# Three orders of work in a four-layer diffusion trunk: retention heads, the gate stage's end, layer 2's gate modulations

## The diff under test

It makes five moves, and leaves the arithmetic as it was. (1) In a retention head's first segments the key transposes of the same step come ahead of the scores, and ScalarE's first two state copies come behind the keys of that step. (2) The gate stage's last four channel tiles are done block by block, and the output projection waits for tiles 12 to 15 one at a time. (3) The last head's last `zt` and `z` move from ahead of the tail into it. (4) Layer 2's modulation groups 16 to 23 (its gates) are loaded and made in layer 2's first stage. (5) On the DMA queue the last head's output weights (`WO3`) come behind the last two pieces of the previous head's.

```diff
+        GATES = [(ct, bi) for ct in range(12) for bi in BI] + [(ct, bi) for bi in BI for ct in range(12, 16)]
...
-            return [(0, ot) for ot in range(16, 24) if l == 0] + [(l + 1, ot) for ot in range(24) if l < 3]
+            return [(l, ot) for ot in range(16, 24) if l % 2 == 0] + [(l + 1, ot) for ot in range(24 if l % 2 == 0 else 16) if l < 3]
...
# TensorE
-            def tail(l, out):
+            def tail(l, out, last_zt=None):
                 for i, (ft, bi) in enumerate(STEPS):
                     out(ft, bi)
                     if i >= 3:
                         rms_sum(l + 1, *STEPS[i - 3])
+                    if i == 4 and last_zt is not None:
+                        last_zt()
...
-                for ct in range(16):
-                    for bi, (t0, n) in enumerate(BLKS):
+                for ct, bi in GATES:
+                    t0, n = BLKS[bi]
...
             def conv_o(l, ft, bi):
...
+                q.wait_ge(dve_done, ("z", l, 12, bi))
+                for c in range(15):
+                    if c > 12:
+                        q.wait_ge(dve_done, ("z", l, c, bi))
+                    e.matmul(by_phase(po, bi), lhsT=wv[:, c, :], rhs=conv_out(c, bi), start=(c == 0), stop=False)
                 q.wait_ge(dve_done, ("z", l, 15, bi))
-                for c in range(15):
-                    e.matmul(by_phase(po, bi), lhsT=wv[:, c, :], rhs=conv_out(c, bi), start=(c == 0), stop=False)
...
+                        for r in SEGK[s]:
+                            ret_kt(l, h, r)
                         ret_sc(l, h, SEGS[s])
                         ret_kv(l, h, 0, s)
                         ret_kv(l, h, 1, SEGB[s])
-                        for r in SEGK[s]:
-                            ret_kt(l, h, r)
...
                         if h == H - 1:
-                            mod_drain(2)
-                mod_drain(4)
-                ret_zt(l, H - 1, 4)
-                tail(l, lambda ft, bi: ret_out(l, H - 1, ft, bi))
+                            mod_drain(1)
+                mod_drain(1)
+                tail(l, lambda ft, bi: ret_out(l, H - 1, ft, bi), lambda: ret_zt(l, H - 1, 4))
...
# ScalarE, retention head
                     ret_ks(l, h, 0)
                     ret_ks(l, h, 3)
-                    ret_state(l, h, 0, 0)
-                    ret_state(l, h, 1, 3)
                     for s in range(NSEG):
                         ret_gate(l, h, 2 * s)
                         ret_gate(l, h, 2 * s + 1)
...
                         for r in SEGK[s]:
                             ret_ks(l, h, r)
+                        if s == 0:
+                            ret_state(l, h, 0, 0)
+                            ret_state(l, h, 1, 3)
...
# DMA issue of a retention layer
                 mod_drain(14)
+                for c in (2, 3):
+                    ret_wo(l, j, 2, c)
+                    mod_drain(1)
                 q.wait_ge(pe_done, ("sc", l, 3, 4))
                 q.wait_ge(dve_done, ("qs", l, 3, 2))
                 e.dma_start(out=WO3.rearrange("p c n -> p (c n)"), in_=rwout_d[j, 3], max_dma_last_dim=4096).then_inc(*wo3_in.mark(l))
-                for c in (2, 3):
-                    ret_wo(l, j, 2, c)
-                    mod_drain(2)
                 mod_drain(6)
```

## The computation

```python
def conv_mixer(h, w_in, dw, dw_b, ln_g, ln_b, w_out):
    a, b, g = jnp.split(h @ w_in, 3, axis=-1)
    u = a * jax.nn.sigmoid(b)
    u = lax.conv_general_dilated(u, dw[:, None, :].astype(u.dtype), ...) + dw_b
    u = jax.nn.silu(layer_norm(u, ln_g, ln_b))
    return (u * jax.nn.silu(g)) @ w_out

def retention_scan(q, k, v, log_gamma, s0):          # per head, chunks of 128
    scores = jnp.einsum('bnihk,bnjhk->bnhij', qc, kc) * decay_in
    o_in = jnp.einsum('bnhij,bnjhv->bnihv', scores, vc)
    kv = jnp.einsum('bnjhk,jh,bnjhv->bnhkv', kc, w_k, vc)
    s_fin, s_prev = lax.scan(lambda s, kv_n: (g_chunk * s + kv_n, s), s0, kv)
    o_x = jnp.einsum('bnihk,ih,bnhkv->bnihv', qc, w_q, s_prev)
    return o_in + o_x, s_fin

for i in range(DEPTH):
    sh, sc, gt = adaln(cond, ada_w[i], ada_b[i])     # silu(cond) @ w + b
    h = rms_norm(x, norm_g[i]) * (1.0 + sc) + sh
    # retention_mixer: scan forward and backward, add, head_norm, * silu(g), @ w_out
    x = x + gt * (conv_mixer(h, ...) if i % 2 == 0 else retention_mixer(h, ...))
```

## The kernel as it stood

| | |
|---|---|
| time, median of 3 runs | 1780.66 us (1779.41 to 1794.25) |
| profiled execution | 1778.53 us |
| span of the profile (slowest core; cores 1762.0 to 1777.0) | 1777.0 us |
| TensorE busy | 1606.9 us (90%) |
| VectorE busy | 1026.4 us (58%) |
| ScalarE busy | 837.9 us (47%) |
| share of TensorE in the chain that ended last | 69% |

### One profiled run, no edit

The page is one execution under the profiler, slowest core; times in us unless marked ns, Lnnn a source line. Parts: engine busy times, 40 slices in busy tenths (PEclk is TensorE's granted clock), DMA queues, the critical chain, the costliest instruction groups (busy, mean ns, idle before and its releaser), DMA issues.

```text
span 1777.0 us, 29335 instructions; the slowest of 8 cores (1762.0 to 1777.0 us)
## 1 busy us (share of the span) xinstructions
PE 1606.9 (90%) x9496; PEld 855.5 (48%) x9496; DVE 1026.4 (58%) x1878; ACT 837.9 (47%) x1601; POOL 169.5 (10%) x285
## 2 busy tenths in 40 slices
PE   1799999979999899998778999999899999989995
PEld 0356655444544444454434565545355444444442
DVE  1555544892546565664675464559536566656586
ACT  1622224673555636346372222267634753564644
POOL 3011110110000100001210111011000000010000
PEclk8899999999999999999989999999899999999998
DMA  9668775554044553527834676347500735274143
GB/s 205 117 107 141 132 135 97 82 86 99 1 86 128 100 138 59 127 68 165 153 52 73 121 136 120 78 84 118 120 1 8 187 56 140 62 143 107 48 108 119
DMA packets 134596, 182.45 MB, mean 103 GB/s; under 512 B 16048, under 2 KB 63152, under 8 KB 133936
## 3 DMA queue, kind: packets, MB, share of 16 engines
q0 software_dynamic: 58656, 92.29, 35.1%
q1 hardware_dynamic: 75792, 88.28, 15.6%
HBM read 203.32 MB, written 47.19 MB: 141 GB/s over the span
## 4 chain that ended last, share of the span: by engine, by line
PE 69%; DVE 9%; DMA 8%; ACT 6%; issue 5%; SPq 2%; DVEq 0%; POOL 0%; ACTq 0%; POOLq 0%
PE ps L433 13%; PE ps L517 11%; PE ps L497 8%; PE ps L444 7%; PE ps L508 6%; PE ps L593 5%; DMA ADA<-rwout 3%; DVE TF L1098 3%; PE ps L568 3%; DMA XT<-xT 2%; DVE AR L1043 2%; PE ps L434 2%; PE ps L594 2%; PE ps L518 2%; PE ps L554 1%
## 5 line engine op out<-in xcount | busy, mean ns | idle before, releaser
L517 PE MATMUL ps<-WB,HT 128*128 128x512 bf16 x1120 | 281.5, 393 | 6.0 <-ACT AR L883 4.6
L433 PE MATMUL ps<-HT,WA 128*128 128x512 bf16 (+1 forms) x1260 | 260.2, 349 | 12.2 <-ACT HT L693 6.5
L1048 DVE SCALAR_TENSOR_TENSOR XT<-ps,MOD,XT 128x512 f32<-128x512 f32 (+1 forms) x240 | 152.2, 658 | 173.6 <-PE ps L594 82.7
L433 PEld LDWEIGHTS ps<-HT,WA 128*128 128x128 bf16 x1260 | 122.4, 99 | 120.3 <-issue 20.2
L517 PEld LDWEIGHTS ps<-WB,HT 128*128 128x128 bf16 x1120 | 111.2, 101 | 143.7 <-issue 26.1
L1003 DVE TENSOR_TENSOR WB<-ps,FST 128x512 bf16<-128x512 f32 (+1 forms) x96 | 57.6, 602 | 191.7 <-ACT FST L709 188.6
L444 PE MATMUL ps<-AR 128*128 128x320 bf16 x1024 | 162.8, 303 | 6.1 <-DMA AR<-WB 6.1
L989 DVE TENSOR_TENSOR AR<-ID,ARF 128x1152 bf16<-128x1152 bf16 x128 | 164.8, 1352 | 2.2 <-PE ps L446 0.5
L497 PE MATMUL ps<-AR 128*128 128x512 bf16 (+1 forms) x720 | 143.0, 352 | 17.4 <-DVE AR L1043 17.4
L709 ACT ACTIVATE FST<-ps 128x512 f32<-128x512 f32 (+1 forms) x96 | 50.4, 526 | 225.6 <-PE ps L434 217.6
L487 PE MATMUL ps<-HT,WA 128*128 128x512 bf16 (+1 forms) x672 | 136.5, 343 | 2.3 <-ACT TB L777 0.9
(11 more groups left out here) (194 smaller groups left out, 2629.4 us busy)
## 6 DMA issues: line engine op xcount, KB each, us to landing
st<-FST SPq DMA_DIRECT2D x160, 256.0 KB, 3.0
WA<-cwin POOLq DMA_DIRECT2D x92, 256.0 KB, 5.3
WB<-rwvg POOLq DMA_DIRECT2D x16, 1024.0 KB, 12.4
AR<-WB SPq DMA_DIRECT2D x256, 45.0 KB, 4.2
AR<-cwout POOLq DMA_DIRECT2D x16, 512.0 KB, 7.7
WA<-rwqk POOLq DMA_DIRECT2D x32, 256.0 KB, 6.5
FST<-ext SPq DMA_DIRECT2D x16, 512.0 KB, 4.8
ADA<-adaw POOLq DMA_DIRECT2D x28, 256.0 KB, 5.9
```

The costliest lines, as they stand in the source:

```text
L433: e.matmul(pa[:, :n], lhsT=w[:, kt, :], rhs=HT[:, kt, t0:t0 + n], start=(kt == 0), stop=False)
L517: e.matmul(pv[:], lhsT=HT[:, kt, t * 128:(t + 1) * 128], rhs=wv[:, kt, :], start=(kt == 0), stop=False)
L1048: e.scalar_tensor_tensor(out=XT[:, ft, t0:t0 + n], in0=pbank(key)[:, :n], scalar=MODS[l][:, 16 + ft, cond_of(bi):cond_of(bi) + 1], in1=XT[ ...
```

## Forecast, written ahead of the run

The prediction took TensorE to bound the kernel, busy for nearly all of the span. Its terms, 20 (heads) + 10 (gate stage) + 14 (loads) + 2 (last z) - 4 (later states) = 42 us, gave 1738 us, range 1718 to 1764.

## Timing with the edit

Change in run time: -1.2%.

| | before | after |
|---|---|---|
| median | 1780.04 us (1777.26 to 1794.25) | 1758.36 us (1757.09 to 1759.49) |
| ratio, 95% interval | | 0.9876 (0.9835 to 0.9918) |
| spans of the cores | 1762.0 to 1777.0 us | 1744.8 to 1756.3 us |

The account below looks back on a forecast made before the run.

Parts of the forecast that it names:

- loads and modulations: Layer 1: reordered output weights remove most of a 7.5 us wait, a third less modulation most of 7.1; about 14 us.
- heads' orders, less the later states: Retention heads: 16 us from the order, 4 us where the clock stays up, less some 4 us for later states.
- gate stage by token blocks: Convolution layers' output projection: first block ready when the gates end; net 5 us a layer, 10 us.
- last z inside the tail: Retention layers' tail: moving the last head's last z into it is worth 2 us.
- ScalarE's late square: Convolution projection: ScalarE's first square ends 19 us after the gates, the fourth group after 14; some 5 us of waiting return.
- The 2.5 us a head: Every retention head: TensorE waits about 2.5 us, 19.9 us in eight heads, where key transposes need a late-freed PSUM bank.
- the late states: Retention heads: later state copies give back some 4 us; at the strongest, banks come free late in all heads, giving 1785 us.
- the moved groups: Layer 2: the eight modulation groups moved there cost the same as before.

## Review

### Why the prediction was half right

The forecast was 1738 us, 42 us faster, with 1718 to 1764 us as its range; measured were 1758.36 us, 21.7 us faster. The direction and the range held, the size came to half. Of its four gains the loads' came in full and the heads' in part, the gate stage's did not come at all, and the last z's was a loss. The main cause of the measured gain is in the loads and the heads: the loads and modulations moved alone brought the kernel to 0.9913 of its time (0.9896 to 0.9929) and made the stages 14.0 us shorter (10.0 in layer 1's heads, 5.4 in its tail, less 1.4 in layer 2), and the heads' orders alone to 0.9941 (0.9912 to 0.997), with 7.2 us in layer 3. The main cause of the missing half, in the gate stage and the last z, is the PSUM bank that the next product claims: it still held what ScalarE had yet to read.

| term | predicted | measured, by stages |
|---|---|---|
| heads' orders, less the later states | 20 - 4 = 16 us | 7.2 us in layer 3; 0.5 to 4.1 in layer 1 |
| gate stage by token blocks | 10 us | 0 us (6.5 us with other banks) |
| loads and modulations | 14 us | 14.0 us alone |
| last z inside the tail | 2 us | 7.1 us lost |

**The gate stage is where the largest step failed.** The prediction said that with the last tiles ordered by token blocks the first block is ready when the gates end, and so the projection can start. The first half was true: that block's last tile was multiplied at 393.76 us, the gates ended at 394.3. But the projection began at 403.41, 0.36 us after ScalarE had read the last gate tile out of the bank that the projection claimed first. Before the change that bank had been about as late, and the operand hardly earlier: it was ready 1.2 us ahead of the product in layer 0 and 0.15 us ahead in layer 2. The profile had named VectorE's multiply as the releaser; the prediction took the name and did not follow the claim, so it missed the second wait that ended within about 1 us of the first. With the ring begun at another bank, and nothing else altered, the gap fell from 9.4 to 1.2 us in layer 0 and from 8.4 to 1.2 in layer 2. The rest of the step was right in kind: ScalarE's late square brought back a wait of 4.34 us where 5 had been forecast. But the next group then ran 1.7 us longer at a lower clock, which was not in the sum, and 6.5 us were left for the two layers where 10 had been summed. (The sum's own terms, 8.7 us of waiting and 2.5 of clock less 5, make 6.2 us a layer and not the 5 that it entered.)

The Trainium skill, Perfetto Trace Analysis, section Optimizing Tensor Performance, advises that independent matmul groups rotate through different PSUM banks, so that one group's evacuation overlaps the next one's matmuls. This kernel does so, and the trace adds a condition: a ring that is entered at the newest bank overlaps nothing (9.4 us), and the same ring entered at the oldest nearly everything (1.2 us).

**The last z had the wrong sign for a like reason.** The prediction put the move at 2 us gained and gave no working for it; what the move can take away is a wait of 2.9 us ahead of layer 3's tail. But there the tail's first projection claimed the bank of the transposes before, which ScalarE empties after scaling the last outputs: it waited 4.5 us, and the waits at the first squares grew by 1.6 us in each layer. Putting the move back shortened layer 3's tail by 5.1 us and layer 1's by 2.0; keeping it and changing only the banks shortened them by 4.8 and 0.6.

**The heads were right in kind.** The 2.5 us a head were a mean: the six heads that follow another had waited 2.96 us each, the first heads of the layers 0.7 and 1.5 us. The wait did move to the key-value products, in smaller pieces, and the late states cost little: TensorE waited 1.5 us in all for a state update. In layer 3, 7.2 us came of the 8 that half of 16 would be. In layer 1 the orders alone gave nothing (400.3 and 400.6 us): TensorE came sooner to the previous head's output weights and waited longer for them, 10.8 us instead of 7.4 as the median of the cores. On top of the moved loads the orders gave 4.1 us there (390.3 to 386.2); other kernels with the same code in that stage took 387.4 to 389.8, so it may be as little as 0.5. Part went to the weights again: that wait was 0 to 1.4 us a core with the loads moved alone, and is 1.6 to 4.3 us in the changed kernel. The step that failed is adding two gains in one layer of which one waits for the other.

**The loads were right**, 14.0 us for 14, though partly by luck: layer 1 gave 15.4 us, and the moved groups made layer 2's first stage 1.4 us longer when they were moved alone, a cost for which the sum had no term.

The terms' sum with 4.1 us for layer 1's heads is 18.2 us; the stage medians together fell by 20.0 us. The 2 us between are within what layer 1's heads vary between kernels of the same code (386.2 to 389.8 us).

### What to carry to other kernels

A product that starts late may wait for its operand or for its PSUM bank, and the two can end together; before reordering the operands, follow the claim and see which tile the bank holds. When a stage with one ring hands over to a stage with another, enter the second ring at the bank that is emptied first. And where a load and an order of work both hold one stage, price them together: the earlier work may only wait longer for the load.

### What was unexpected of the hardware

In layer 3's heads TensorE was idle almost as long after the change as before it: 377.30 - 362.67 = 14.6 us against 384.80 - 368.42 = 16.4 us. Most of the gain is in its busy time, 5.7 us less for the same matmuls, and the granted clock of that stretch rose from 0.97 to 1.00. The head starts show where. The first two rows are the start of layer 3's second head before the change; the other two are after it, in layer 3's second head and in layer 1's.

```profile
1466.78 0.22 PE L532 MATMUL ps<-IDB,AR 128*128 128x128 bf16 x1 [2.96 <-ACT AR L832]
1468.73 3.15 PE L517 MATMUL ps<-WB,HT 128*128 128x512 bf16 x7 [0.92 <-ACT AR L883]
...
1449.80 1.67 PE L524 MATMUL ps<-WB,HT 128*128 128x512 bf16 x7 [0.86 <-ACT AR L890]
...
605.70 3.15 PE L524 MATMUL ps<-WB,HT 128*128 128x512 bf16 x7 [0.86 <-ACT AR L890]
```

Before, behind waits of 0.43, 2.96 and 0.92 us, the next value product took 3.15 us instead of 1.67. It was slow in the same way at all 48 such starts (the three later heads of two layers, on eight cores). After, the waits are of 0.40, 1.32 and 0.86 us with products between. The product kept its 1.67 us in layer 3's second head, at a granted clock of 1.00, and took 3.15 us behind the same waits in layer 1's, where the clock from 601 to 607 us was 0.87. Of the 32 starts with these three waits it kept its time in 21 and was slow in 11. So waits in shorter pieces kept the clock often and not always; and as their sum is shorter too, 2.6 us for some 4.3, it is not shown which of the two helped. In layer 0's projection, with other banks, a single wait of 4.34 us cost another 1.7 us in the next group (5.08 us for 3.40). Of a clock between two levels the Trainium skill, TensorE: Matmul & The Clock Gate, Part 1, gives 1.2 and 2.4 GHz; the stretches at 0.60 and 0.63 are mostly at the lower one.

A product that waits for a bank can be told from one that waits for its operand by the time between: in these traces the convolution's first projection begins 0.35 to 0.36 us after the end of the SiLU that reads its bank, on all cores and in banks 0, 1 and 3, and 0.15 us after the end of the VectorE multiply where the operand came last.
